# Second attention: stationary values, moving transposed weights, and the softmax division ahead of the transposes

## Chip, cores and metric

The kernel runs on one core of a Trainium2 chip. The metric is the time of one execution on the device in microseconds (us). The engines are PE (TensorE, matmuls), DVE (VectorE), ACT (ScalarE), POOL (GpSimd) and SP (SyncE, which issues DMAs). Each takes its instructions in program order, and they wait for each other by semaphores.

## What is computed

The reference is a two-layer trunk over 1024 tokens of 1024 values in float32: a differential attention, an MLP, shared keys and values from the stream, a sliding-window attention (the second attention) and another MLP. The change touches the second attention alone. It has 16 query heads in four groups; the four heads of a group share keys and values of 64 columns. Tokens are taken in chunks of 64, and a query sees its own chunk and the one before.

```python
def swa_sink_attention(h, w_q, q_g, sinks, w_o, k, v):
    q = (h @ w_q).reshape(b, s, B_KV_HEADS, B_GROUP, B_HEAD_DIM)
    q = rms_norm(q, q_g) * (B_HEAD_DIM ** -0.5)
    ...
    logits = jnp.einsum('bnqhgd,bnkhd->bnhgqk', qc, kb).astype(f32)
    logits = logits - slopes[None, None, :, :, None, None] * dist[None, :, None, None, :, :]
    ...
    p = jax.nn.softmax(jnp.concatenate([logits, sink], axis=-1), axis=-1)[..., :-1]
    o = jnp.einsum('bnhgqk,bnkhd->bnqhgd', p.astype(vb.dtype), vb)
    return o.reshape(b, s, B_Q_HEADS * B_HEAD_DIM) @ w_o
```

## The kernel before

Each engine has a program of its own, written out by hand. Products in full precision are made of high and low parts: a value is split into a rounded high part (ACT copies it) and the rest (DVE subtracts, `low`), and `three` multiplies high by high, high by low and low by high.

The second attention goes over four groups of heads (`g`), and in each over eight blocks of 128 queries (`s`). `steps` writes one such step for every engine, and step t = 8 g + s holds pieces of several blocks at once. On PE a step holds, in this order:
- the projection of the queries of the next block (`project`, 24 products of 256 columns). Ahead of its last six come `transpose_q`, the transposes of the queries of block t-1, and the transposes of the attention weights `pb` of block t-2 into the banks `trb` (four heads by up to two blocks of keys);
- the scores of block t-1 (12 products on half of the rows each);
- the values product of block t-2 into the bank `pv`: the transposed weights of one head and one block of keys are stationary, and the values `vb` move, high and low part side by side in 128 columns. That is 4 heads x 2 key blocks x 2 parts of the weights = 16 products, 8 for the first block of a group, which has one block of keys;
- two transposes of `osb`, the divided outputs of block t-3, into half a bank of `score`. ACT copies them to `oT`, which shares its memory with `xT` and bears that name in the trace.

DVE takes in a step: the low part of the transposed queries (`qTb_lo`), the low parts of the transposed weights (`wTb_lo`, one instruction per bank), the scores plus distances with their maxima (four custom instructions, L1761), three small instructions up to the negated maxima `nm_b` (L1770), the norms of the next query block (L1709 to L440), and last `den_b`, its reciprocal `rc_b`, the sum of the two halves of `pv` (`osum`, L1786) and the product with `rc_b` (`osb`, L1789).

ACT takes: `qTb_hi`, `wTb_hi` (one per bank), the squares and the copy of the projected queries, the exponentials of the four heads (L1289, after `nm_b`), the exponential of the sinks (`es_b`, L1291), and the copy to `xT`. POOL refines the reciprocal square roots of the norms, scales the queries (L874), and makes in the second step of each group the distances of its four heads (`bias_b`, L895). In step 6 of a group ACT and DVE also split the next projection's weights (`wb_hi`, `wb_lo`), in step 0 the group's transposed keys (`kTb_hi`, `kTb_lo`). The exponentials of block t-1 are made in step t, over 192 keys, and over 128 for the first block of a group.

The values come from an earlier projection. There ACT wrote their high parts and DVE the low ones, into `vb`.

## Time and profile before

| what | value |
|---|---|
| time, median of three runs | 2393.85 us (2392.53 to 2394.03) |
| profiled execution | 2394.06 us |
| its span in the profile | 2392.3 us |
| second attention, steps 1 to 34 | about 1395 to 1655 us of the span |
| mean granted clock of PE | 0.975 of full |

Times of rows are from the span's start. PE's matmuls overlap: a row's length runs to the end of the results, and the distance of two starts is what an instruction costs in a stream. On the other engines also the next instruction can start slightly ahead of the end of the one before. A wait names the engine and the instruction that ended it. PE stands for the matmuls and PEld for the weight loads beside them.

### The profile page before, as it was taken

The numbers are of one execution on the slowest core, as the hardware profiler recorded it, in microseconds if no ns is written. First come the engines' busy times: TensorE is split into PE (matmuls) and PEld (weight loads), VectorE is DVE, ScalarE is ACT, GpSimd is POOL, SyncE is SP. The second block draws the span as 40 slices with busy tenths as digits, with TensorE's granted clock in tenths as the row PEclk, the third lists the DMA queues.
The fourth block names the chain that finished last, engine by engine and source line by source line (L and its number), as shares of the span: only waits on it lengthen the run. The fifth ranks groups of instructions, "written<-read, shape, count | busy, mean of one in ns | idle before, by whom it ended". The sixth has DMA issues, their size and how long they took to land.

```text
span 2392.3 us, 36506 instructions
## 1 busy us (share of the span) xinstructions
PE 2231.4 (93%) x11916; PEld 1910.2 (80%) x11916; DVE 1591.2 (67%) x3173; ACT 1156.5 (48%) x2476; POOL 832.6 (35%) x1461
## 2 busy tenths in 40 slices
PE   6999899986999999999999889998999999899998
PEld 5888788884778888777788888887878888788777
DVE  5677677776376666677766457886576666776773
ACT  4455555553354555534444246664455545543342
POOL 2333222335462222323335245553552222332331
PEclk9999999997999999999999899997999999999999
DMA  6011000001324444744552200003334444763452
GB/s 194 28 28 28 27 27 27 1 19 36 124 87 150 146 145 146 281 156 157 176 176 89 71 19 19 18 1 96 120 102 145 145 148 159 257 237 97 136 178 84
DMA packets 186756, 255.86 MB, mean 107 GB/s; under 512 B 15072, under 2 KB 135904, under 8 KB 181984
## 3 DMA queue, kind: packets, MB, share of 16 engines
q1 hardware_dynamic: 186592, 253.82, 31.9%
q8 instruction: 86, 1.41, 0.2%
q14 instruction: 78, 0.64, 0.1%
HBM read 174.09 MB, written 79.69 MB: 106 GB/s over the span
## 4 chain that ended last, share of the span: by engine, by line
PE 66%; DVE 18%; issue 8%; ACT 5%; DVEq 1%; POOLq 1%; DMA 0%; POOL 0%; ACTq 0%; SPq 0%
PE score L1814 42%; PE trb L1814 13%; PE proj L1814 5%; PE pv L1814 4%; ACT p L946 3%; DVE xop L1324 3%; DVE p L1451 3%; DVE w_op L1324 1%; PE trb L2141 1%; DVE wa_lo L1324 1%; DVE p L1470 1%; DVE coef_a L1465 1%; DVE xT L1550 1%; DVE stat_m L1421 1%; DVE nm_a L1456 1%
## 5 line engine op out<-in xcount | busy, mean ns | idle before, releaser
L1814 PE MATMUL score<-xop,w_op 128*128 128x512 f32 x3840 | 895.0, 392 | 25.2 <-DVE xop L1324 11.3
L1814 PEld LDWEIGHTS score<-xop,w_op 128*128 128x128 f32 x3840 | 721.7, 189 | 185.4 <-issue 36.4
L788 POOL TENSOR_TENSOR w_quad<-w_quad,w_sum 128x512 f32<-128x512 f32 x64 | 99.5, 1555 | 809.5 <-DVE w_op L1324 809.5
L1814 PE MATMUL trb<-xop,w_op 128*128 128x512 f32 x1536 | 363.5, 392 | 4.9 <-DVE w_op L1324 2.0
L1814 PEld LDWEIGHTS trb<-xop,w_op 128*128 128x128 f32 x1536 | 288.5, 188 | 68.5 <-issue 5.2
L912 ACT ACTIVATE w_op<-w_quad 128x512 fp32r<-128x512 f32 (+1 forms) x336 | 216.2, 645 | 247.2 <-PE score L1814 165.6
L1324 DVE TENSOR_TENSOR w_op<-w_quad,w_op 128x512 fp32r<-128x512 f32 (+1 forms) x336 | 286.5, 856 | 43.5 <-ACT w_op L912 43.5
L1550 DVE TENSOR_TENSOR xT<-score,xT 128x512 f32<-128x512 f32 x160 | 109.8, 686 | 157.6 <-PE score L1814 150.5
L1814 PE MATMUL proj<-wa_hi,a_hi 128*128 128x384 f32 x480 | 166.0, 346 | 9.8 <-DVE v_parts L1325 5.3
L946 ACT ACTIVATE p<-p,nm_a,slopes 128x128 f32<-128x128 f32 (+7 forms) x124 | 106.5, 860 | 140.2 <-DVE nm_a L1456 140.1
L1814 PE MATMUL score<-a_hi,w_op 128*128 128x512 f32 x512 | 162.0, 397 | 3.8 <-DVE w_op L1324 3.8
L1814 PE MATMUL proj<-wa_hi,a_lo 128*128 128x384 f32 x480 | 161.0, 335 | 0.0
L1814 PE MATMUL proj<-wa_lo,a_hi 128*128 128x384 f32 x480 | 160.7, 335 | 0.0
L1324 DVE TENSOR_TENSOR xop<-xop 128x1024 fp32r<-128x1024 f32 x112 | 143.3, 1290 | 17.6 <-ACT xop L912 17.6
L912 ACT ACTIVATE quad<-score 128x512 f32<-128x512 f32 x96 | 57.3, 597 | 187.2 <-PE score L1814 179.0
L912 ACT ACTIVATE w_op<-w_sum 128x512 fp32r<-128x512 f32 x128 | 77.0, 627 | 107.7 <-PE score L1814 52.7
L448 POOL TENSOR_TENSOR chain_p<-rstd_qk 128x8 f32<-128x8 f32 x96 | 19.8, 206 | 312.4 <-DVE rstd_qk L440 303.0
L1814 PEld LDWEIGHTS score<-a_hi,w_op 128*128 128x128 f32 x512 | 98.2, 192 | 25.2 <-DVE w_op L1324 4.3
L912 ACT ACTIVATE xop<-xop 128x1024 fp32r<-128x1024 f32 x112 | 115.7, 1046 | 4.9 <-DMA xop<-u_dram 4.9
L1550 DVE TENSOR_TENSOR quad<-trb,quad 128x512 f32<-128x512 f32 x64 | 44.2, 690 | 109.4 <-PE trb L1814 74.4
L1814 PE MATMUL proj<-wb_hi,b_hi 128*128 128x256 f32 x320 | 98.3, 307 | 7.1 <-DVE wb_lo L1325 6.1
L1814 PE MATMUL pv<-v_parts,wT_hi 128*128 128x256 f32 x288 | 81.8, 314 | 21.6 <-DVE wT_lo L1324 21.5
(256 smaller groups left out, 4505.7 us busy)
## 6 DMA issues: line engine op xcount, KB each, us to landing
xop<-u_dram SPq DMA_DIRECT2D x112, 512.0 KB, 5.9
u_dram<-quad SPq DMA_DIRECT2D x32, 1536.0 KB, 9.6
w_quad<-in_mlp_w_up SPq DMA_DIRECT2D x64, 512.0 KB, 5.3
w_quad<-in_mlp_w_down SPq DMA_DIRECT2D x64, 512.0 KB, 5.0
wa_raw<-in_a_w_qkv SPq DMA_DIRECT2D x96, 128.0 KB, 2.4
quad<-xT_dram SPq DMA_DIRECT2D x32, 256.0 KB, 4.2
xT_dram<-xs SPq DMA_DIRECT2D x32, 256.0 KB, 2.8
u_dram<-quad SPq DMA_DIRECT2D x32, 256.0 KB, 3.8
```

The lines of the kernel that those rows point to most:

```text
L788: return pool.tensor_tensor(out, x, y, ALU.subtract)
L912: return nc.scalar.activation(out, in_, ACT.Copy, scale=scale)
L946: nc.scalar.activation(p[:, 0:keys], p[:, 0:keys], ACT.Exp, bias=nm_a[i][:, c:c + 1], scale=one(slopes, h), accum_out=ssum[par][:, c, s:s ...
L1324: return nc.vector.tensor_tensor(out, full, hi.bitcast(F32), ALU.subtract)
L1421: nc.vector.tensor_reduce(m, sq_a[:, :].rearrange("p (a d) -> p a d", d=HD), AX_X, ALU.add)\
L1451: nc.vector.tensor_tensor_reduce(out=p[:, 0:keys], in0=score[c][:, 0:keys], in1=dist_a[:, S - keys:S], scale=1.0, scalar=LOWEST, op0=ALU.a ...
L1456: nc.vector.tensor_scalar(nm_a[i][:, :], mx_a[i][:, :], one(slopes, h), -1.0, ALU.mult, ALU.mult)\
L1465: nc.vector.scalar_tensor_tensor(out=coef_a[:, :], in0=ssum[par][:, 0, s:s + 1], scalar=neg_lam[:, 0:1], in1=rcp_a[:, :], op0=ALU.mult, op ...
L1470: nc.vector.scalar_tensor_tensor(out=p, in0=p1s[i][:, 0:keys], scalar=coef_a[:, 0:1], in1=p, op0=ALU.mult, op1=ALU.add).then_inc(mixed, 1)
L1550: return nc.vector.tensor_tensor(out, a, b, ALU.add)
L1814: return nc.tensor.matmul(out, a, b, start=start, stop=stop, **kw)
L2141: last = nc.tensor.transpose(trb[b][:, P * j:P * (j + 1)], pb[s % 2][:, j, P * b:P * (b + 1)], ident[:, :])
```

## The change

- The values are kept as they come (`v_raw`, written by ACT). POOL makes from them, group by group and one block a step, `v_two`: the high part twice side by side in 128 columns, and the low part likewise (`two_values`).
- The values product turns round: `v_two` is stationary, and the transposed weights of all four heads move, 512 columns at once. Of the four combinations of parts three remain, so a block has six products (three with one block of keys). The output arrives transposed already: rows 0 to 63 and 64 to 127 hold the same 64 value columns, and ACT takes the even heads from the one half and the odd ones from the other, in two copies to `oT`. The transposes of outputs, `osum` and `osb` are dropped. The product takes turns between two banks.
- The softmax division moves from the outputs to the weights: DVE multiplies `pb` by `rc_b` in place ahead of the transposes.
- PE transposes and uses the weights of a block one step later (block t-3 in step t).
- The loops of the middle groups on PE are written out; on POOL the last group is.

```diff
@@ POOL
+            def two_values(b, g):
+                raw = v_raw[:, b, bass.ds(g * HD, HD)].unsqueeze(1).to_broadcast([P, 2, HD])
+                hi, lo = (v_two[:, b, i, :].rearrange("p (a d) -> p a d", d=HD) for i in range(2))
+                pool.tensor_copy(hi, raw)
+                pool.drain()
+                pool.tensor_tensor(lo, raw, hi.bitcast(F32), ALU.subtract).then_inc(v_made, 1)
...
                     q_norm(g * NB + s, s % 4)
+                    if not lag:
+                        for b in range(3 * s, min(3 * s + 3, NB)):
+                            pool.wait_ge(pb_free, NB + b + 1)
+                            two_values(b, 0)
+                    if s < 5 and lag:
+                        pool.wait_ge(pvb_ready, g * NB + (s - (3 if s < 4 else 4)))
+                        two_values(s + 3, g)
+                    elif s >= 5 and not last:
+                        pool.wait_ge(pvb_ready, g * NB + (s - 3))
+                        two_values(s - 5, g + 1)
@@ ACT
-                copy(vb[:, s, :, 0, :], proj_bank(NB + s)[:, 0:256].rearrange("p (a d) -> p a d", d=HD),
-                     row_r[:, s:s + 1]).then_inc(vb_hi_done, 1)
+                copy(v_raw[:, s, :], proj_bank(NB + s)[:, 0:256], row_r[:, s:s + 1]).then_inc(pb_free, 1)
...
-                        act.wait_ge(ot_ready, t - 2)
+                        act.wait_ge(pvb_ready, t - 2)
...
+                        for e in range(2):
+                            rows = slice(HD * e, HD * (e + 1))
+                            last = copy(oT[rows, bass.ds(g_o * 2, 2), P * o_t:P * (o_t + 1)],
+                                        pv_bank(o_t)[rows, :].rearrange("p (a e n) -> p e a n", e=2, n=P)[:, e, :, :])
+                        last.then_inc(ot_free, 1)
@@ DVE, between the low parts of the weights and the maxima
+                    if (s >= 2 or lag) and (proj_on or s < 2):
+                        lo = P if s == 2 else CH
+                        dve.wait_ge(expb_done, t - 1)
+                        nc.vector.tensor_tensor(den_b[:, :], sm_b[s % 2][:, :], es_b[s % 2][:, :], ALU.add)
+                        dve.drain()
+                        nc.vector.reciprocal(rc_b[:, :], den_b[:, :])
+                        dve.drain()
+                        e = pb[s % 2][:, :, lo:256]
+                        nc.vector.tensor_tensor(e, e, rc_b[:, :].unsqueeze(2).to_broadcast([P, GRP, 256 - lo]), ALU.mult)\
+                            .then_inc(pb_scaled, 1)
@@ DVE, after the norms: den_b, rc_b, osum and osb removed
@@ PE
-                            pe.wait_ge(expb_done, t - 1)
+                            pe.wait_ge(pb_scaled, t - 2)
...
-                        for j in range(GRP):
-                            for kc in kcs:
-                                v = vb[:, blk - 1 + kc, bass.ds(g_v, 1), :, :].rearrange("p a b d -> p (a b d)")
-                                for part in (wTb_hi, wTb_lo):
-                                    last = mm(pv[:, P * j:P * (j + 1)], part[:, kc, P * j:P * (j + 1)], v,
-                                              kc == kcs[0] and part is wTb_hi, kc == 1 and part is wTb_lo)
+                        terms = [(kc, v, w) for kc in kcs for v, w in ((0, wTb_hi), (0, wTb_lo), (1, wTb_hi))]
+                        for n, (kc, v, w) in enumerate(terms):
+                            last = mm(pv_bank(blk)[:, :], v_two[:, blk - 1 + kc, v, :], w[:, kc, :], n == 0, n == len(terms) - 1)
                         last.then_inc(pvb_ready, 1)
-                    if s >= 3 or lag:
-                        pe.wait_ge(osb_ready, t - 2)
-                        for a in range(2):
-                            last = nc.tensor.transpose(
-                                score[1][:, HALF + P * a:HALF + P * (a + 1)],
-                                osb[(s - 3) % 2][:, 2 * a:2 * a + 2, :].rearrange("p a d -> p (a d)"), ident[:, :])
```

DVE before, in a regular step, from the negated maxima of one block to the first maxima of the next (`ISA` is the custom instruction with the maximum):

```order
L1770 TENSOR_SCALAR nm_b<-mx_b 128x4
L1709 TENSOR_REDUCE stat_m<-sq_b 128x4
L1715 TENSOR_SCALAR chain_b<-stat_m,msq 128x4
L438 TENSOR_SCALAR chain_s<-chain_b 128x4
L440 TENSOR_SCALAR rstd_q<-chain_s 128x4
L1780 TENSOR_TENSOR den_b<-sm_b,es_b 128x4
L1782 RECIPROCAL rc_b<-den_b 128x4
L1786 TENSOR_REDUCE osum<-pv 128x256
L1789 TENSOR_TENSOR osb<-osum,rc_b 128x256
L1324 TENSOR_TENSOR qTb_lo<-score,qTb_hi 128x256
L1324 TENSOR_TENSOR wTb_lo<-trb,wTb_hi 128x512 x2
L1761 ISA pb,mx_b<-score,bias_b 128x192
```

DVE after, the same piece of a step:

```order
L1802 TENSOR_SCALAR nm_b<-mx_b 128x4
L1734 TENSOR_REDUCE stat_m<-sq_b 128x4
L1740 TENSOR_SCALAR chain_b<-stat_m,msq 128x4
L438 TENSOR_SCALAR chain_s<-chain_b 128x4
L440 TENSOR_SCALAR rstd_q<-chain_s 128x4
L1349 TENSOR_TENSOR qTb_lo<-score,qTb_hi 128x256
L1349 TENSOR_TENSOR wTb_lo<-trb,wTb_hi 128x512 x2
L1777 TENSOR_TENSOR den_b<-sm_b,es_b 128x4
L1779 RECIPROCAL rc_b<-den_b 128x4
L1782 TENSOR_TENSOR pb<-pb,rc_b 128x4x192
L1793 ISA pb,mx_b<-score,bias_b 128x192
```

`den_b` and `rc_b` moved from behind the norms to the place right ahead of the maxima, with a multiplication of 768 values per partition behind them.

ACT before, in a regular step, from the exponentials on:

```order
L1289 ACTIVATE pb,sm_b<-pb,nm_b 128x192 x4
L1291 ACTIVATE es_b<-esin_b 128x4
L912 ACTIVATE xT<-score 128x2x128
L912 ACTIVATE qTb_hi<-score 128x256
L912 ACTIVATE wTb_hi<-trb 128x512 x2
```

ACT after, the same piece:

```order
L1311 ACTIVATE pb,sm_b<-pb,nm_b 128x192 x4
L1313 ACTIVATE es_b<-esin_b 128x4
L935 ACTIVATE xT<-pv 64x2x128 x2
L935 ACTIVATE qTb_hi<-score 128x256
L935 ACTIVATE wTb_hi<-trb 128x512 x2
```

One copy of outputs between the exponentials and the high part of the queries has become two, over half of the partitions each.

## Rows read from the trace of the kernel before

**Rows 1.** The page's span, and its costliest group: line, operation, tiles, count, busy, mean ns.
```profile
span 2392.3 us, 36506 instructions
...
L1814 PE MATMUL score<-xop,w_op 128*128 128x512 f32 x3840 | 895.0, 392 | 25.2 <-DVE xop L1324 11.3
```

**Rows 2.** Stretches: us, PE, PEld, DVE, ACT, POOL busy, clock, DMA share, GB/s.
```profile
1520.00:1580.00 60.00, 56.71 (x499) 53.59 (x497) 48.10 (x182) 37.27 (x126) 30.60 (x117) 0.97 0.00 0
...
1640.00:1660.00 20.00, 17.63 (x72) 14.96 (x71) 10.46 (x26) 9.72 (x20) 2.18 (x3) 0.51 0.04 11
```

**Rows 3.** Timeline of PE over a regular step: start, length, engine, line, operation.
```profile
1483.97 0.33 PE L1814 MATMUL pv<-vb,wTb_hi 128*128 x1
...
1485.82 0.40 PE L2191 MATMUL score<-ident,osb 128*128 128x128 f32 x2
...
1485.97 0.36 PE L1814 MATMUL proj<-wb_hi,b_hi 128*128 128x256 f32 x1
...
1490.11 0.36 PE L1814 MATMUL score<-kTb_hi,qTb_hi 64*128 64x192 f32 x2
...
1491.04 0.33 PE L1814 MATMUL pv<-vb,wTb_hi 128*128 x1
```

**Rows 4.** Waits, 1400 to 1655 us: engine and line, awaited; total, times, longest.
```profile
ACT pb L1289 <- DVE nm_b L1770: 71.9, 29, 5.3
...
PE trb L2141 <- ACT es_b L1291: 8.3, 6, 4.0
```

**Rows 5.** Timeline of ACT, from one block's exponentials to the next ones.
```profile
1533.77 0.46 ACT L1289 ACTIVATE pb<-pb,nm_b 128x192 f32<-128x192 f32 x1 [2.20 <-DVE nm_b L1770]
...
1535.63 0.36 ACT L912 ACTIVATE xT<-score 128x256 f32 x1
1535.89 0.37 ACT L912 ACTIVATE qTb_hi<-score 128x256 fp32r<-128x256 f32 x1
1536.47 1.09 ACT L912 ACTIVATE wTb_hi<-trb 128x512 fp32r<-128x512 f32 x2 [0.21 <-PE trb L2141]
...
1540.49 0.46 ACT L1289 ACTIVATE pb<-pb,nm_b 128x192 f32<-128x192 f32 x1 [2.14 <-DVE nm_b L1770]
```

**Rows 6.** Timeline of DVE over the same step, and its end.
```profile
1537.10 1.29 DVE L1324 TENSOR_TENSOR wTb_lo<-trb,wTb_hi 128x512 fp32r<-128x512 f32 x2 [0.27 <-ACT wTb_hi L912]
1538.64 0.36 DVE L1761 CUSTOM_DVE_ANT_0 pb<-score,bias_b 128x192 f32<-128x192 f32 x1 [0.25 <-PE score L1814]
...
1541.53 0.15 DVE L1780 TENSOR_TENSOR den_b<-sm_b,es_b 128x4 f32<-128x4 f32 x1
...
1542.01 0.69 DVE L1786 TENSOR_REDUCE osum<-pv 128x256 f32<-128x512 f32 x1
1542.79 0.43 DVE L1789 TENSOR_TENSOR osb<-osum,rc_b 128x256 f32<-128x256 f32 x1
```

**Rows 7.** Timeline of ACT: first exponentials of blocks 8, 9 and 16.
```profile
1465.50 0.40 ACT L1289 ACTIVATE pb<-pb,nm_b 128x128 f32<-128x128 f32 x1 [2.02 <-DVE nm_b L1770]
...
1472.22 0.46 ACT L1289 ACTIVATE pb<-pb,nm_b 128x192 f32<-128x192 f32 x1 [2.22 <-DVE nm_b L1770]
...
1527.05 0.40 ACT L1289 ACTIVATE pb<-pb,nm_b 128x128 f32<-128x128 f32 x1 [2.00 <-DVE nm_b L1770]
```

**Rows 8.** Timeline of POOL and DVE at the stage's first maxima.
```profile
1397.70 2.33 POOL L895 TENSOR_TENSOR bias_b<-dist_b,slopes 128x256 f32<-128x256 f32 x4
...
1400.28 0.29 DVE L1761 CUSTOM_DVE_ANT_0 pb<-score,bias_b 128x128 f32<-128x128 f32 x1 [1.17 <-PE score L1814]
```

**Rows 9.** Timeline of POOL and DVE near the end of the stage.
```profile
1629.69 1.04 POOL L739 CAST a_hi<-xT 128x1024 fp32r<-128x1024 f32 x1
...
1630.87 2.34 POOL L741 TENSOR_TENSOR a_lo<-xT,a_hi 128x1024 fp32r<-128x1024 f32 x1
1630.90 2.34 DVE L1770 TENSOR_SCALAR nm_b<-mx_b 128x4 f32<-128x4 f32 x1
```

**Rows 10.** Chain of waits, 1640 to 1655 us: start, us, what.
```profile
1648.49 3.66 PE pv L1814 x16
```

More of the change, by code:

```diff
@@ L100, in plan_b @@
     for s in steps:
-        if (s >= 2 or has_lag) and (len(steps) == NB or s < 2):
+        if s >= 3 or has_lag:
             for b in range(2):
-                if b == 1 or s != 2:
+                if b == 1 or s != 3:
                     uses["p", s, b] = n[b]
@@ L248, in trunk @@
         qraw_b = [sb(f"qraw_b{i}", [P, 256], F32, scope) for i in range(4)]
-        osb = [sb(f"osb{i}", [P, GRP, HD], F32, scope) for i in range(2)]
+        pad_o = sb("pad_o", [P, 2 * 256], F32, scope)
         sq_b = sb("sq_b", [P, 256], F32, scope)
@@ L472, in qkv_bank, with pv_bank @@
             return pv if isinstance(h, int) and h < 0 and s % 2 == 0 else proj
+        def pv_bank(blk):
+            return (pv, bank[1][1])[blk % 2]
         def score_cols(j, lo):
@@ L875, in q_norm, with group @@
                     .then_inc(qb_normed, 1)
-            def group(g, lag):
+            def two_values(b, g):
[4 more added lines that the diff above has]
+                pool.tensor_tensor(lo, raw, hi.bitcast(F32), ALU.subtract).then_inc(v_made, 1)
+            def group(g, lag, last=False):
                 if lag:
@@ L898, in group @@
                     q_norm(g * NB + s, s % 4)
+                    if not lag:
[8 more added lines that the diff above has]
+                        two_values(s - 5, g + 1)
             group(0, False)
-            with pool.Fori(1, KVH) as g:
+            with pool.Fori(1, KVH - 1) as g:
                 group(g, True)
+            group(KVH - 1, True, True)
             pool.wait_ge(pb_ready, 6 * NB)
@@ L1732, in _ @@
             rsqrt_guess(dve, rstd_k[:, :, :].rearrange("p a b -> p (a b)"), chain_k, NB * KVH).then_inc(rstdb, 1)
-            for s in range(NB):
-                dve.wait_ge(vb_hi_done, s + 1)
-                low(vb[:, s, :, 1, :], proj_bank(NB + s)[:, 0:256].rearrange("p (a d) -> p a d", d=HD),
-                    vb[:, s, :, 0, :], row_r[:, s:s + 1]).then_inc(pb_free, 1)
             def steps(g, lag, proj_on, which, more=True):
@@ L2209, in _ @@
             steps(0, False, True, range(NB))
-            with pe.Fori(1, KVH - 1) as g:
+            for g in range(1, KVH - 1):
                 steps(g, True, True, range(NB))
```

48 lines of the change are left out of this document (14 added, 34 removed).

## Prediction

> **What bounds the kernel now.** I read first the span and the costliest groups [rows 1], then the stretches of the second attention [rows 2], because all edits lie there. Between 1520 and 1580 us PE works 56.7 of 60 us at full clock while VectorE has 48.1, ScalarE 37.3 and GpSimd 30.6: PE looks like the bound. The timeline of PE over one step [rows 3] confirms it for a regular step: from the first values product at 1483.97 to the next one at 1491.04 are 7.07 us, all of it matmuls but some 0.2 us. Of these the 16 values products take 1.85 us and the two output transposes 0.15 us.
>
> The waits of the other engines [rows 4] tell of a second bound close behind. ScalarE waits 71.9 us for nm_b, the negated maxima, and PE itself waits 8.3 us for the exponentials. So there is a loop: maxima (VectorE), exponentials (ScalarE), transposes (PE), copies of the high parts (ScalarE), low parts (VectorE), maxima of the next block. I call E the start of a block's exponentials. Where PE has less to do, E to E is 6.72 us, 1533.77 to 1540.49 [rows 5]. That is the loop alone, only 0.35 us under PE's 7.07 us.
>
> **The change on PE.** Products per block fall from 16 of 128 columns to six of 512. A 512-column product costs 895.0 us / 3840 = 0.233 us [rows 1], six are 1.40 us: 0.45 us less. The output transposes give 0.15 us. PE's regular step would be 7.07 - 0.60 = 6.47 us.
>
> **The change in the loop.** The order on VectorE puts the division (den_b, rc_b, and pb times rc_b over 4 x 192 values) behind the low parts of the transposed weights and ahead of the next maxima. Before, the division came after nm_b was out, where ScalarE was at its exponentials and nobody waited. Now the maxima, nm_b and so the next exponentials are queued behind it. I follow one step from E = 0 with the distances of rows 5 and 6:
> - the first copy of outputs starts at 1.86 (1533.77 to 1535.63). A copy lets the next one start 0.26 later (1535.63 to 1535.89); there are two now, since each handles 64 partitions but as many values per partition. So qTb_hi starts at 2.38, where it was 2.12;
> - the first wTb_hi follows 0.28 later, at 2.66. Before it started at 2.70, as it waited for PE's transposes, which waited for the exponentials. The transposes now need only a block scaled a step earlier, so that wait goes and pays for the second copy;
> - wTb_lo starts 0.63 later and takes 1.29 (1536.47, 1537.10) [rows 5, 6]: its end is at 4.58;
> - den_b and rc_b take 0.48 up to the next long instruction (1541.53 to 1542.01), starting 0.07 ahead of that end: the multiplication starts at 4.99;
> - its length is in no row. VectorE needs 0.43 us for 256 values per partition (1542.79) and 1.29 / 2 = 0.65 for 512. A line through both gives 0.87 for 768; the instruction reads both inputs from SBUF as the one of 0.43 does, and I take 0.95. The ends are 0.65 (no dearer than 512 values) and 1.29 (three times 0.43);
> - the maxima start 0.07 ahead of its end, at 5.87. The scores have been ready for a microsecond, and the old wait of 0.25 for them goes. From the maxima to E are 1.85 (1538.64 to 1540.49): the next E is at **7.72 us**.
>
> So the loop grows from 6.72 to 7.72 us and is longer than PE's 7.07 us before and its 6.47 us after. In a regular step the kernel loses 0.65 us, and all that PE gained turns into idle time of PE (7.72 - 6.47 = 1.25 us). PE isn't late itself: its next scores need the low part of q, which is there at 2.38 + 0.37 + 0.43 and some 0.1 for handing over, about 3.3 after E, and from the end of the values product (4.6 + 1.4 = 6.0) the 4.14 us from 1485.97 to 1490.11 [rows 3] end at 10.1, that is 2.4 after the next E. VectorE has the removed reduction (0.69) and multiplication (0.43) less, but that was time in which it would otherwise have waited.
>
> **One group of eight blocks** takes 61.55 us from E to E, 1465.50 to 1527.05 [rows 7]. Four regular steps lose 0.67 each, 2.7 in all. The step after the half block and the one with one transposed bank were loop-bound at 6.72 (1465.50 to 1472.22) and have only 128 columns to scale or one bank to split: +0.45 each, 0.9. The step in which the next projection's weights are split, and the one with the keys, were bound by VectorE's and ScalarE's queues, into which the 1.0 us of division falls nearly whole: +1.0 and +0.8. Sum +5.4 us a group, twice 5.4 for the middle groups.
>
> **The first group** has more. GpSimd makes v_two for three blocks ahead of the distances bias_b, which started at 1397.70 and ended at 1400.03, just ahead of the first maxima at 1400.28 [rows 8]. One v_two is a cast and a subtraction of 128 values: the subtraction lies under the 2.33 / 4 = 0.58 of 256 values, the cast between 0.1 (an eighth of 1.04) and 1.04 [rows 9]. I take 0.85 for both, three are 2.5 us: the first E moves by 2.3 us. Three more v_two stand ahead of the third query row and two ahead of the fourth. Nothing hidden would make it 5.1 us by the third block, all hidden 2.5; with what slack GpSimd has I get 3.6. The remaining steps of the group add 4.4 as above: +8.0 us. From the second group on one v_two a step (0.85 us) is covered by GpSimd's idle half.
>
> **The end.** The last group has no weights to split: 0.45 x 2 + 0.65 x 3, then two steps in which GpSimd's long instructions already hold up VectorE, +0.4 each: +3.6 us. After the last exponentials the clock is at its lower level (0.51 of full between 1640 and 1660 us) [rows 2]. There the values product took 3.66 us [rows 10], six of 512 columns at twice the 0.2 us take about 2.6; the reduction, its multiplication and the transposes go (0.69, 0.43, 0.5) and the division comes in (1.4), the second copy adds 0.3: about -1.2 us. The V projection loses one VectorE instruction a block that nobody waited for: nothing, between -0.5 and 0.
>
> **Sum**: 8.0 + 5.4 + 5.4 + 3.6 - 1.2 = +21.2 us. The profiled execution took 2394.06 us (span 2392.3, the rest around it), 0.2 over the median 2393.85 of the runs. That gives 2415.
>
> **A rule against the change.** Around 1630.9 a VectorE instruction on four values takes 2.34 us while GpSimd's subtraction of 2.34 us runs [rows 9]: the two exclude each other. The Trainium skill (SBUF — State Buffer, Who interferes with whom) states that a VectorE instruction with two SBUF inputs contends with a GpSimd instruction that reads SBUF, and that whichever comes second stands still until the first is through. The trace agrees that one of the two stands still, in that row. By that rule the new multiplication, which reads pb and rc_b from SBUF, would be open to GpSimd's work; rival 1 is what it would do here.
>
> **Rivals.**
> 1. *GpSimd holds the loop up.* GpSimd is busy half of the time [rows 2], with a scaling of 256 values (0.58, as in rows 8) and the new cast and subtraction (0.85) in each step. Where they fall beside the division or the small instructions ahead of nm_b, VectorE would stand still as in rows 9. If 0.3 us a step falls on the path, 31 steps add 9 us: 2424. For it: rows 9, and that GpSimd scales a row in the very part of the step where the division now stands. Against it: if the division starts first, it is GpSimd that waits, and nobody waits for it. 17%.
> 2. *The loop stays hidden and PE's gain counts* (the other side). The division costs the loop 5.87 - 4.58 = 1.29 us. Under 0.64 us (7.07 - 6.43) the kernel would gain in regular steps, and at nothing the loop is 6.43, PE's step 6.47, so 0.6 us a regular step is won: some 25 steps x 0.6 = 15, less 5 us of the first group, 2384. For it: the busy shares, PE being the busiest. Against it: VectorE's order, in which the division stands between the low parts and the maxima. 7%.
> 3. *It cancels.* Division at 0.65 us and the second copy free, so that the loop is 7.3 and the start hidden, less the gains where PE waits now: up to 2400, and 2394 if the steps at the boundaries gain. 5%.
> 4. *The clock falls.* PE idles 1.25 us a step. Between 1520 and 1580 us, where PE once waited that long, the granted clock was 0.97, but near the end, with waits of several us, 0.51. At that level 16 small products take 3.66 instead of 1.85 us [rows 10, 3], so PE's step would be about 12.9 us against 7.72: four such steps cost 21 us more, 2436. 5%.
>
> **How the numbers follow.** The forecast with its sizes (2407 to 2421) has 66%. The length of the multiplication alone moves it by 31 x 0.3 = 9 us down or 10 up. The range 2403 to 2427 holds the forecast and most of rival 1 and leaves out 2, 4 and most of 3, under 2 in 10. A measurement of this kernel can tell about 0.2% (5 us) from no change. Faster by more: 0.07, within: 0.05, slower: 0.88.
>
> **What would show it.** E to E at 7.5 to 7.9 us in regular steps. PE's wait for the scores' low part of q above 1 us a step. No ScalarE wait before qTb_hi. pb times rc_b at 0.9 to 1.0 us, right ahead of the maxima. The first exponentials 2 us later. Granted clock at 0.97 or above between 1460 and 1600 us. I would be wrong if PE stayed over 94% busy in the stage, if the multiplication took under 0.6 us, or if the values products ran longer than 0.3 us each.

## The result and the profile after

The changed kernel takes 2435.31 us (median; 2434.42 to 2437.67) against 2393.84: slower by a ratio of 1.0176 (95% interval 1.0158 to 1.0194). The profiled execution took 2435.71 us with a span of 2433.7, so its span is 41.4 us longer than that of [rows 1]. The forecast was +21.2, 2415 us, in a range that ended at 2427.

First the page of the changed kernel: span, busy time of the engines, and the group of [rows 1].

```profile
span 2433.7 us, 35766 instructions
...
PE 2232.5 (92%) x11552; PEld 1899.0 (78%) x11552; DVE 1587.6 (65%) x3133; ACT 1166.7 (48%) x2508; POOL 871.5 (36%) x1525
...
L1830 PE MATMUL score<-xop,w_op 128*128 128x512 f32 x3840 | 896.7, 392 | 24.9 <-DVE xop L1349 11.2
```

The MLPs' products didn't move (895.0 to 896.7 us). Next the stretch that answers to [rows 2], and the waits that answer to [rows 4], here from 1395 to 1700 us, the whole stage of the changed kernel.

```profile
1520.00:1580.00 60.00, 51.03 (x367) 46.20 (x368) 41.26 (x143) 30.84 (x104) 35.03 (x115) 0.90 0.06 18
```

```profile
ACT pb L1311 <- DVE nm_b L1802: 109.2, 32, 6.9
DVE qTb_lo L1349 <- ACT qTb_hi L935: 55.4, 28, 3.4
...
PE score L1830 <- DVE qTb_lo L1349: 33.1, 20, 7.5
```

In the same 60 us PE has 51.0 us busy where it had 56.7, and every engine but GpSimd works less: no engine is full, and a loop of waits is the bound. ScalarE's wait for `nm_b` went from 71.9 to 109.2 us, and PE now waits 33.1 us for the low part of the queries, 7.5 of them in one wait near the end of the stage.

One regular step of the loop, on ScalarE, VectorE, GpSimd and PE (timelines, as [rows 5, 6, 3]). E to E is 1581.61 - 1573.37 = 8.24 us.

```profile
1573.37 0.46 ACT L1311 ACTIVATE pb<-pb,nm_b 128x192 f32<-128x192 f32 x1 [3.66 <-DVE nm_b L1802]
...
1575.24 0.75 ACT L935 ACTIVATE xT<-score 64x256 f32 x2
1576.02 0.38 ACT L935 ACTIVATE qTb_hi<-score 128x256 fp32r<-128x256 f32 x1
1576.30 1.08 ACT L935 ACTIVATE wTb_hi<-trb 128x512 fp32r<-128x512 f32 x2
...
1581.61 0.46 ACT L1311 ACTIVATE pb<-pb,nm_b 128x192 f32<-128x192 f32 x1 [3.57 <-DVE nm_b L1802]
```

```profile
1576.92 1.29 DVE L1349 TENSOR_TENSOR wTb_lo<-trb,wTb_hi 128x512 fp32r<-128x512 f32 x2
...
1578.61 0.96 DVE L1782 TENSOR_TENSOR pb<-pb,rc_b 128x768 f32<-128x768 f32 x1
1579.49 0.35 DVE L1793 CUSTOM_DVE_ANT_0 pb<-score,bias_b 128x192 f32<-128x192 f32 x1
...
1580.79 0.46 DVE L1799 TENSOR_TENSOR mx_b<-mx_b,sinks 128x4 f32<-128x4 f32 x1
...
1581.41 0.16 DVE L1802 TENSOR_SCALAR nm_b<-mx_b 128x4 f32<-128x4 f32 x1
```

```profile
1578.76 0.87 POOL L456 TENSOR_TENSOR rstd_q<-rstd_q,chain_p 128x4 f32<-128x4 f32 x1
...
1580.77 0.46 POOL L887 TENSOR_TENSOR v_two<-v_raw,v_two 128x128 fp32r<-128x128 f32 x1 [0.15 <-issue]
```

```profile
1561.19 0.36 PE L1830 MATMUL score<-kTb_hi,qTb_hi 64*128 64x192 f32 x2 [1.43 <-DVE qTb_lo L1349]
...
1578.36 0.47 PE L1830 MATMUL pv<-wTb_hi,v_two 128*128 128x512 f32 x1 [0.24 <-DVE wTb_lo L1349]
...
1579.82 0.28 PE L1830 MATMUL proj<-wb_hi,b_hi 128*128 128x256 f32 x1
```

The multiplication takes 0.96 us and stands right ahead of the maxima, as forecast. Two things are longer than forecast. The two copies of outputs start 1.87 us after E and `qTb_hi` at 2.65, not 2.38: each of the two is 0.39 us ahead of what follows it, where the one copy before had been 0.26 ahead [rows 5]. And `mx_b`, four values, takes 0.46 instead of 0.16 us: beside it GpSimd's subtraction for `v_two` takes 0.46 us in the same moment. PE's values product is 1579.82 - 1578.36 = 1.46 us (forecast 1.40).

The step in which the next projection's weights are split is 13.40 us in the second group (E at 1517.98 and 1531.38) where it was 9.37. PE's wait there, and the granted clock around it (the third number from the end), first in the changed kernel:

```profile
1520.06 0.55 PE L1830 MATMUL proj<-wb_hi,b_hi 128*128 128x256 f32 x1 [3.09 <-DVE wb_lo L1350]
```

```profile
1516.00:1518.00 2.00, 0.97 (x3) 0.24 (x1) 1.81 (x12) 1.50 (x5) 1.32 (x4) 0.50 0.00 0
1518.00:1520.00 2.00, 0.00 (x0) 0.00 (x0) 1.38 (x6) 2.00 (x10) 0.38 (x2) 0.50 0.01 4
1520.00:1522.00 2.00, 1.94 (x9) 1.97 (x10) 2.00 (x6) 0.58 (x2) 1.35 (x5) 0.50 0.00 0
1522.00:1524.00 2.00, 2.00 (x11) 2.00 (x11) 0.69 (x2) 0.00 (x0) 1.16 (x6) 0.50 0.09 6
```

PE had waited 1.19 us for the low part of the queries and 0.52 us for that of the weights just before. Its clock was at the lower level (1.2 GHz) from 1516 on, ahead of the wait of 3.09 us, and stayed there up to 1525. In the kernel before the wait at this place was shorter, and the clock was at 0.60 and 0.54 for the two slices of 2 us behind it:

```profile
1501.77 0.39 PE L1814 MATMUL proj<-wb_hi,b_hi 128*128 128x256 f32 x1 [1.42 <-DVE wb_lo L1325]
```

The start of the stage, as [rows 8] (GpSimd, then VectorE), and the end, as [rows 10] (PE and ScalarE):

```profile
1398.87 0.29 POOL L885 CAST v_two<-v_raw 128x128 fp32r<-128x128 f32 x1
...
1401.40 2.33 POOL L907 TENSOR_TENSOR bias_b<-dist_b,slopes 128x256 f32<-128x256 f32 x4
...
1403.89 0.29 DVE L1793 CUSTOM_DVE_ANT_0 pb<-score,bias_b 128x128 f32<-128x128 f32 x1 [3.60 <-POOL bias_b L907]
```

```profile
1687.03 0.77 PE L1830 MATMUL pv<-wTb_hi,v_two 128*128 128x512 f32 x1 [3.77 <-DVE wTb_lo L1349]
...
1689.72 1.91 PE L2157 MATMUL trb<-ident,pb 128*128 128x128 f32 x8
...
1693.13 0.77 PE L1830 MATMUL score<-wTb_hi,v_two 128*128 128x512 f32 x1 [1.50 <-DVE wTb_lo L1349]
```

```profile
1684.96 1.09 ACT L935 ACTIVATE wTb_hi<-trb 128x512 fp32r<-128x512 f32 x2
```

Read from the exponentials' starts, with E1 to E32 for the 32 blocks, the difference of the two spans splits so:

| part | before | after | difference | forecast |
|---|---|---|---|---|
| before the stage (same code) | | | +1.2 | 0 |
| rest up to E1 | | | +2.4 | +2.3 |
| first group, E1 to E9 | 63.6 | 72.5 | +8.9 | +5.7 |
| second group, E9 to E17 | 61.5 | 71.8 | +10.3 | +5.4 |
| third group, E17 to E25 | 61.5 | 71.3 | +9.7 | +5.4 |
| last group, E25 to E32 | 54.4 | 61.2 | +6.8 | +3.6 |
| from E32 to the last copy of outputs | 11.5 | 14.5 | +3.0 | -1.2 |
| behind it | | | -0.9 | 0 |
| sum | | | +41.4 | +21.2 |

Outside E1 to E32 the times vary: GpSimd's `kn`, ahead of all that the variants below edit, starts between 1370.1 and 1378.1 us in their profiles, and what comes behind E32 takes 747.6 to 753.8 us. So E1 to E32 (241.1 us before, 276.9 after) is the sharper measure beside the whole time.

### The profile page after: what moved, and what is told of

It is laid out like the page before. It is cut to its first block, busy times and chain, and to the rows that moved or that the text cites. A ratio compares the mean times of both kernels' runs of the same rounds, so it can differ in the third digit from the quotient of the medians.

```text
span 2433.7 us, 35766 instructions
## 1 busy us (share of the span) xinstructions
PE 2232.5 (92%) x11552; PEld 1899.0 (78%) x11552; DVE 1587.6 (65%) x3133; ACT 1166.7 (48%) x2508; POOL 871.5 (36%) x1525
## 4 chain that ended last, share of the span: by engine, by line
PE 58%; DVE 19%; issue 9%; ACT 8%; DVEq 2%; DMA 2%; POOLq 1%; POOL 1%; ACTq 0%; SPq 0%
PE score L1830 39%; PE trb L1830 12%; PE proj L1830 3%; ACT p L969 3%; DVE p L1476 3%; DVE xop L1349 3%; PE pv L1830 2%; ACT pb L1311 2%; DVE w_op L1349 1%; DVE pb L1793 1%; DVE p L1495 1%; DVE coef_a L1490 1%; DVE wa_lo L1349 1%; DVE xT L1575 1%; DVE stat_m L1446 1%
## 5 line engine op out<-in xcount | busy, mean ns | idle before, releaser
L1830 PE MATMUL score<-xop,w_op 128*128 128x512 f32 x3840 | 896.7, 392 | 24.9 <-DVE xop L1349 11.2
L1311 ACT ACTIVATE pb<-pb,nm_b 128x192 f32<-128x192 f32 (+1 forms) x128 | 55.8, 437 | 109.2 <-DVE nm_b L1802 109.2
```

Source lines behind the costliest of these rows:

```text
L1311: nc.scalar.activation(pb[par][:, j, lo:256], pb[par][:, j, lo:256], ACT.Exp, bias=nm_b[par][:, j:j + 1], accum_out=sm_b[par][:, j:j + 1])
L1830: return nc.tensor.matmul(out, a, b, start=start, stop=stop, **kw)
```

## Experiments

Each starts from the changed kernel. The division means `den_b`, `rc_b` and pb times rc_b. A regular step is below one of the two between the third and the fifth block's exponentials of a group (7.07 us before, 8.22 in the changed kernel), read in the two middle groups. The kernel before, run again beside the variants, had medians of 2394.45 to 2396.14 us, up to 2.3 over the 2393.84 above. The ratios are to those runs. Differences to the changed kernel's 2435.31 are less sure by as much.

**The division behind the negated maxima** (the one part that the loop was said to suffer from, moved):

```diff
@@ DVE
-                    (division, between the low parts and the maxima)
...
                             .then_inc(nmb_ready, 1)
+                    (division)
                     if proj_on and (s < NB - 1 or more):
                         norms(t + 1, s + 1)
```

> The changed kernel with the division (den_b, rc_b, pb times rc_b) right behind nm_b on VectorE, ahead of the norms, instead of ahead of the maxima. Theory 1 (the division lies in the loop from exponentials to exponentials): the division then runs beside the exponentials, 1.3 us leave the loop, E to E in regular steps falls from 8.23 to 6.7 to 7.0 us, and the kernel from 2435 to 2385 to 2397 us. Theory 2 (the later stage of the pipeline, PE or the lower clock holds the step): E to E stays above 7.9 us and the kernel within 8 us of 2435.

Measured: 2403.46 us, ratio to the kernel before 1.0028 (1.0013 to 1.0043). Regular steps are 6.75 to 7.1 us, E1 to E32 is 241.8 us: 35.0 of the stage's 35.7 us are gone. The place of the division carried most of the loss. The whole time came out above the expected 2385 to 2397. Its span is 9.7 us over that of the kernel before, of which only 0.7 lies between E1 and E32; 2.1 lie ahead of `kn`, 2.4 from `kn` to E1 (the start, below) and 4.5 behind E32, which these rows don't explain. Inside the stage the division isn't free yet: here the multiplication meets GpSimd's scaling of the queries. Timelines of VectorE, GpSimd and PE:

```profile
1554.90 0.96 DVE L1802 TENSOR_TENSOR pb<-pb,rc_b 128x768 f32<-128x768 f32 x1
1555.02 1.32 POOL L878 TENSOR_TENSOR qraw_b<-qraw_b,rstd_q 128x256 f32<-128x256 f32 x1
...
1556.40 0.43 PE L2140 MATMUL score<-ident,qraw_b 128*128 128x128 f32 x2
```

The scaling takes 1.32 us where it is 0.61 alone, and PE's transposes of the queries start right behind it; they wait for it seven times between 1420 and 1640 us, 7.9 us in all.

**No division at all:**

```diff
@@ DVE
                         nc.vector.tensor_tensor(den_b[:, :], sm_b[s % 2][:, :], es_b[s % 2][:, :], ALU.add)
-                        dve.drain()
-                        nc.vector.reciprocal(rc_b[:, :], den_b[:, :])
-                        dve.drain()
-                        e = pb[s % 2][:, :, lo:256]
-                        nc.vector.tensor_tensor(e, e, rc_b..., ALU.mult)
                             .then_inc(pb_scaled, 1)
```

> The changed kernel without the reciprocal and the multiplication of pb by rc_b (the softmax is not divided); den_b stays at its place and signals the transposes. It prices the two in the loop. Theory 1: 0.25 + 0.88 = 1.13 us less a step, E to E about 7.1 us, kernel 2398 to 2404 us. Theory 2: under 8 us less.

This kernel leaves the division out, so its results are wrong. Measured: 2395.19 us, ratio 1.0000 (0.9989 to 1.0011); regular steps 6.7 to 6.9 us, E1 to E32 234.8. The step fell further than expected (to 7.1): with the reciprocal and the multiplication went also most of the meetings of `mx_b` with GpSimd, which is 0.16 to 0.38 us in these steps. This puts the whole price of the division in its place at 276.9 - 234.8 = 42 us. The rest of the change is worth at most 6.3 us in the stage, as the kernel before did its division too. The step with the weights' split is 9.16 us here in the second group, with PE's wait for `wb_lo` at 1.90 us and its clock at 1.00: the whole growth of that step, from 9.37 to 13.40, goes with the division.

**The odd heads' copy on VectorE**, behind the norms, so that ScalarE has one copy ahead of `qTb_hi`:

```diff
@@ ACT
-                        for e in range(2):
+                        copy(oT[0:HD, ...], pv_bank(o_t)[0:HD, :]...).then_inc(ot_free, 1)
@@ DVE, behind norms
+                    if s >= 3 or lag:
+                        dve.wait_ge(pvb_ready, t - 2)
+                        nc.vector.tensor_copy(oT[HD:P, ...], pv_bank(o_t)[HD:P, :]...).then_inc(ot_free1, 1)
```

> The changed kernel with the copy of the odd heads' outputs on VectorE, behind the norms, where it waits for the high part of q. The copies are 0.39 us apart in the changed kernel, against the 0.26 in the prediction. Theory 1: 0.39 us a step leave the loop, E to E 7.8 to 7.9 us, kernel 2421 to 2426 us. Theory 2, or a copy that is hidden: no change beyond 2 us.

Measured: 2417.83 us, ratio 1.0092 (1.0076 to 1.0109); regular steps 7.4 to 7.7, E1 to E32 258.7. It gained 17.5 us, where 9 to 14 were expected. ScalarE's timeline of the one copy that is left, with E at 1563.76:

```profile
1565.63 0.36 ACT L937 ACTIVATE xT<-score 64x256 f32 x1
1565.89 0.36 ACT L937 ACTIVATE qTb_hi<-score 128x256 fp32r<-128x256 f32 x1
```

Alone, the copy on 64 partitions is 0.26 us ahead of the next, so `qTb_hi` starts 2.13 us after E instead of 2.65: 0.52 us are gone, not 0.39. The rest is that GpSimd's work has moved against VectorE's small instructions. In the second group `mx_b` takes 0.33 us in one regular step and 0.21 in the other, for 0.46: 8.22 - 0.52 - 0.13 = 7.57 and 8.22 - 0.52 - 0.25 = 7.45, measured 7.56 and 7.44. In the third group the subtraction for `v_two` (1570.98, 0.46 us) meets `nm_b` instead (1571.00, 0.47 for 0.16), and that step is 7.74. This kernel also shows what the clock costs. Two groups have the same code and nearly the same wait; PE (timeline) and clock (stretches), first of the second group, then of the third:

```profile
1516.00 0.36 PE L1838 MATMUL proj<-wb_hi,b_hi 128*128 128x256 f32 x1 [3.09 <-DVE wb_lo L1351]
...
1580.95 0.55 PE L1838 MATMUL proj<-wb_hi,b_hi 128*128 128x256 f32 x1 [3.36 <-DVE wb_lo L1351]
```

```profile
1516.00:1518.00 2.00, 2.00 (x16) 2.00 (x17) 2.00 (x6) 0.51 (x4) 1.30 (x5) 1.00 0.00 0
...
1581.00:1583.00 2.00, 2.00 (x9) 2.00 (x10) 2.00 (x6) 0.46 (x4) 1.26 (x6) 0.50 0.00 0
```

Where the clock stayed, the split step took 10.74 us, where it fell, 12.84: 2.1 us, of which 0.3 is the longer wait. The variant with the division behind the norms (below) has such a pair too, 9.62 and 11.88 us after waits of 3.48 and 3.69. In the one that joins it with two other edits the three waits are 3.34, 3.35 and 3.34 us and the steps 9.54 (clock at 1.00), 11.83 and 11.95 (at 0.50). One fall costs some 2 us here.

**GpSimd's v_two ahead of its norm steps**, so that it falls elsewhere than on `mx_b`:

```diff
@@ POOL, q_norm
                 pool.wait_ge(rstdb, t + 2)
+                if first:
+                    first()        # two_values of this step
```

> The changed kernel with GpSimd making v_two as soon as it has the next row's norms, ahead of its own chain of small instructions, so that the subtraction no longer meets mx_b (0.46 instead of 0.16 us there). The first group is as it was. Theory 1 with GpSimd's hold-up as a part of it: 0.3 us a step less, E to E about 7.9 us, kernel 2425 to 2430 us. If GpSimd's hold-up is by chance beside the path: no change beyond 2 us.

Measured: 2438.59 us, ratio 1.0177 (1.0160 to 1.0194); regular steps 8.1 to 8.2, E1 to E32 275.9. A miss: 2425 to 2430 was expected. `v_two` is out of the way, but `mx_b` mostly still takes 0.34 us, since the scaling of the queries has come into its place (GpSimd and VectorE, timeline):

```profile
1584.77 0.61 POOL L880 TENSOR_TENSOR qraw_b<-qraw_b,rstd_q 128x256 f32<-128x256 f32 x1
...
1585.07 0.34 DVE L1802 TENSOR_TENSOR mx_b<-mx_b,sinks 128x4 f32<-128x4 f32 x1
```

In one step `mx_b` is at 0.17 and the next small instruction, `esin_b`, takes 0.44 beside the scaling; that step is 8.22 us. Moving one instruction of GpSimd only chose another one to meet.

**The multiplication done twice** in its place, the second time by ones:

```diff
@@ DVE
+                        dve.drain()
+                        nc.vector.tensor_tensor(e, e, ones..., ALU.mult)
```

> The suspected cost doubled: in the changed kernel pb is multiplied twice ahead of the maxima, the second time by ones (the numbers stay the same). Theory 1 (whatever stands between the low parts and the maxima lies on the loop in full): a second multiplication of 0.96 us starting about 0.9 us behind the first makes every regular E to E 0.9 to 1.0 us longer, 9.1 to 9.2 us, and the kernel 26 to 32 us longer, about 2461 to 2468. Rival (PE or the clock sets the step of 8.2 us and the division hides behind it): E to E grows by under 0.4 us and the kernel by under 12.

Measured: 2460.60 us, ratio 1.0270 (1.0251 to 1.0289); 25 us over the changed kernel, just under the expected 26 to 32; regular steps 8.96. VectorE's timeline:

```profile
1584.95 0.96 DVE L1782 TENSOR_TENSOR pb<-pb,rc_b 128x768 f32<-128x768 f32 x1
1585.99 0.96 DVE L1784 TENSOR_TENSOR pb<-pb,ones 128x768 f32<-128x768 f32 x1
...
1588.17 0.16 DVE L1801 TENSOR_TENSOR mx_b<-mx_b,sinks 128x4 f32<-128x4 f32 x1
```

The second one starts 1.04 us later, and the step grows by 0.74: in this arrangement `mx_b` is back at 0.16 us, 0.30 less. 1.04 - 0.30 = 0.74. What stands between the low parts and the maxima lies on the loop in full in these steps.

**The start in another place:** GpSimd makes the first group's distances and all eight blocks of v_two ahead of its first query row.

```diff
@@ POOL, steps
+                if not lag:
+                    (four bias_b)
+                    for b in range(NB):
+                        pool.wait_ge(pb_free, NB + b + 1)
+                        two_values(b, 0)
                 for s in range(NB):
...
-                        for b in range(3 * s, min(3 * s + 3, NB)):
-                            pool.wait_ge(pb_free, NB + b + 1)
-                            two_values(b, 0)
```

> One part done in another place, the rest as in the changed kernel: GpSimd makes the first group's distances and all eight v_two ahead of the first query row instead of between its rows. It prices the start. Theory 1 (three v_two ahead of the distances move the first E by some 2.5 us and those behind hold up the next two rows): the first maxima no longer wait for the distances, the first E comes 2 to 4 us earlier after the start of the stage, E1 to E9 is 65 to 71 us instead of 72.6, the kernel 3 to 6 us shorter. Rival (the start is set by something else, the values' own projection or PE): the first E stays within 1 us of where it was and the kernel within 2 us.

Measured: 2427.94 us, ratio 1.0139 (1.0124 to 1.0154), 7.4 us under the changed kernel, where 3 to 6 were expected. Counted from GpSimd's `kn` ahead of the stage, E1 comes at 30.1 us instead of 32.4 (before: 30.0), so the three v_two cost 2.4 us there; E1 to E9 is 67.3 instead of 72.5, so those behind them cost 5.3 there. The second group is then 1.2 us longer than in the changed kernel, so that E1 to E32 gains 3.9 us.

**The division behind the norms**, the place where the old division of the outputs stood, still ahead of the weights' split:

```diff
@@ DVE
                         norms(t + 1, s + 1)
+                    (division)
```

> One part undone in another way: the division stands behind the norms of the next query block (where the old output division stood), no longer ahead of the maxima. It tells whether what the division costs is its place or its work. Theory 1 (the division costs only where the maxima wait behind it; and in the variant that put it ahead of the norms, the norms, GpSimd's refinement and scaling of the queries, and so PE's query transposes, came 1.4 us late): here nothing waits behind it but the low parts of the next step, so E to E is 6.5 to 6.8 us in a regular step, the long step at a group's boundary 9 to 10.5 us, E1 to E32 235 to 240 us (changed kernel 276.9, kernel before 241.1), the whole kernel 2388 to 2397. Rival (the extra block of lag, the added GpSimd work and the written-out loop cost by themselves): the stage stays at 242 or above and the kernel at 2400 or more.

Measured: 2413.77 us, ratio 1.0066 (1.0047 to 1.0084); regular steps 7.2 to 7.4, E1 to E32 255.1. A miss, and a telling one. The numbers are those of the rival (242 us or above, 2400 or more), but its cause, that lag, GpSimd's work and the written-out loop cost by themselves, is ruled out by the 234.8 us of the kernel without a division, which has all three. Timelines of VectorE and PE:

```profile
1567.24 0.96 DVE L1804 TENSOR_TENSOR pb<-pb,rc_b 128x768 f32<-128x768 f32 x1
...
1568.26 1.09 PE L2157 MATMUL trb<-ident,pb 128*128 128x128 f32 x8 [0.49 <-DVE pb L1804]
```

The extra step between division and transposes is none in time: PE's transposes of the next step come right behind the multiplication and wait for it, and behind them the high and low parts and the maxima. I read this as a second loop through the same engines, of 7.22 us.

**The same with the copy on VectorE and the early start:** this joins three of the edits above.

> Three parts changed together: the division behind the norms; VectorE takes the odd heads' copy of outputs (behind the division) and ScalarE only the even heads'; GpSimd makes the first group's distances and all eight blocks of v_two ahead of the first query row, in time in which it would idle. Theory 1: the loop loses the division (1.3 us), a copy on ScalarE (0.4) and is no longer the bound, PE's step of 6.47 us and the small instructions are: E to E 6.4 to 6.6 us, E1 to E32 230 to 236 us, the first E 2 to 4 us earlier than in the changed kernel, the kernel 2380 to 2390, that is under the kernel before. Rival 1 (GpSimd's and VectorE's long instructions meet wherever they stand and hold the loop): E to E 6.8 to 7.1, kernel 2393 to 2400. Rival 2 (PE's clock falls at the boundaries as often as now): the boundary step stays at 11 us or more.

Measured: 2408.65 us, ratio 1.0054 (1.0034 to 1.0073); regular steps 7.2 to 7.4 again, E1 to E32 255.2. Another miss: 2380 to 2390 was expected. The copy, worth 0.5 to 0.8 us a step in the other loop, is worth nothing in this one: it isn't on it. So a new theory: VectorE has no free place for the division. Ahead of the maxima it holds up the exponentials, behind the norms PE's transposes, and between both it delays the norms and meets GpSimd's scaling.

**The multiplication on ScalarE**, which waits for `nm_b` in every step:

```diff
@@ DVE, at the head of a step
+                    dve.wait_ge(expb_done, t - 1)
+                    (den_b)
+                    nc.vector.reciprocal(rc_b[:, :], den_b[:, :]).then_inc(rc_made, 1)
@@ ACT, behind the copy of the projected queries, ahead of the exponentials
+                        act.wait_ge(rc_made, t - 1)
+                        for j in range(GRP):
+                            e = pb[s % 2][:, j, (P if s == 2 else CH):256]
+                            last = copy(e, e, rc_b[:, j:j + 1])
+                        last.then_inc(pb_scaled, 1)
```

> One part moved to another engine: the multiplication of pb by rc_b is done by ScalarE, four copies with a scale, between its copy of the projected queries and the exponentials, where it waits 2.1 us for nm_b; VectorE makes only den_b and rc_b, at the head of its step, where it waits 0.6 us for the high part of the queries. Theory 2, formed after the division behind the norms came out at 7.22 us (the division has no free place on VectorE: ahead of the maxima it holds up the exponentials, ahead of the norms GpSimd's scaling of the queries, behind the norms PE's transposes of the weights, which wait 0.5 us for it): off VectorE it costs nothing, E to E is 6.5 to 6.75 us, E1 to E32 230 to 237 us, the kernel 2388 to 2397. Rival (any added work on the ring of engines costs, as ScalarE then has 5.9 us of work in a step): 6.9 to 7.4 us, the kernel 2402 or more.

Measured: 2394.72 us, ratio 0.9995 (0.9984 to 1.0006); regular steps 6.7 to 6.9, E1 to E32 236.1. It is within 1.3 us of the kernel without a division in the stage: with the multiplication off VectorE the division is nearly free.

**This with the copy on VectorE and the early start:**

> The same with two more parts: the odd heads' copy of outputs on VectorE behind the norms, and the first group's distances and v_two ahead of its first row. Theory 2: E to E 6.45 to 6.65 us, the first E 2 to 4 us earlier, E1 to E32 227 to 235 us, the kernel 2380 to 2391 and so under the kernel before (2394) for the first time. Rival (GpSimd's step of 6.1 us of work, held up by VectorE's copies, is the next bound): 6.7 to 6.9 us, the kernel 2392 to 2398.

Measured: 2379.10 us, ratio 0.9933 (0.9920 to 0.9947), the best of all; only this and the next are measurably under the kernel before. E1 to E32 is 222.0 us, the second group 57.9 (61.5 before). Both are better than the ranges expected (227 to 235 us, 2380 to 2391). Single regular steps are 6.0 to 6.9 us, 6.5 in the mean. ScalarE's and PE's timelines:

```profile
1544.82 1.15 ACT L942 ACTIVATE pb<-pb,rc_b 128x192 f32<-128x192 f32 x3
1546.74 0.46 ACT L1325 ACTIVATE pb<-pb,nm_b 128x192 f32<-128x192 f32 x1 [0.77 <-DVE nm_b L1808]
```

```profile
1544.77 0.47 PE L1843 MATMUL pv<-wTb_hi,v_two 128*128 128x512 f32 x1
...
1551.32 0.47 PE L1843 MATMUL score<-wTb_hi,v_two 128*128 128x512 f32 x1
```

ScalarE still waits 0.77 us for the maxima behind its multiplications. From one values product to the next PE needs 6.55 us and waits for nobody between them, with 7.07 before [rows 3]: here PE's gain counts.

**The division on VectorE right behind nm_b, with the copy and the early start:**

> Three parts: the division on VectorE right behind nm_b and ahead of the norms, the odd heads' copy on VectorE behind the norms, the first group's distances and v_two ahead of its first row. Theory 2: GpSimd's 6.1 us of work with its scaling held up 0.7 us by the multiplication is a ring of 6.75 us in regular steps, as without the other two parts, so 6.7 to 6.9; E1 to E32 236 to 242 us, the kernel 2394 to 2402. Rival (the copies on ScalarE were the bound there): 6.4 to 6.55 us and the kernel under 2391.

Measured: 2390.34 us, ratio 0.9977 (0.9964 to 0.9989); regular steps 6.7 to 6.8, E1 to E32 234.9. The steps are as expected; E1 to E32 and the whole are 1 and 4 us under their ranges, and the whole is where the rival (under 2391) had it. So this place on VectorE is the cheapest of the three tried, but the kernel is 11 us behind the version with ScalarE's multiplication, 13 between E1 and E32.

**The division behind the weights' split, in that step alone:**

```diff
@@ DVE
-                    (division)
+                    if due and s != NB - 2:
+                        divide()
...
                             wb_split(g + 3, 4)
+                    if due and s == NB - 2:
+                        divide()
```

> One part moved in one step of eight: where the next projection's weights are split (step 6 of a group), the division stands behind that split instead of ahead of the maxima; all other steps are as in the changed kernel. Theory 3 (the 13.4 us step at a group's boundary, 9.4 in the kernel before, is the division's 1.3 us ahead of wb_lo, and what PE's wait of 3.1 us for wb_lo does to the clock): PE waits 1.5 to 2.1 us for wb_lo, the granted clock stays at 1.00 in that stretch, the boundary step is 10.0 to 11.0 us, the step ahead of it 7.0 (8.2 now), regular steps stay at 8.22, and the kernel is 9 to 14 us shorter than the changed one, 2421 to 2426. Rival (the boundary is held by something else, such as the keys' split or ScalarE's split of the weights): the boundary step stays above 12.5 us and the kernel within 5 us of 2435.

Measured: 2429.27 us, ratio 1.0144 (1.0124 to 1.0165), 6.0 us under the changed kernel, less than the 9 expected. PE's wait for `wb_lo` falls to 1.67, 1.83 and 1.89 us, the split steps to 10.96, 12.04 and 11.05 (12.79, 13.40 and 13.00 in the changed kernel), the step ahead to 7.6. PE's timeline of the third group shows what was not foreseen:

```profile
1584.28 0.35 PE L1834 MATMUL proj<-wb_hi,b_hi 128*128 128x256 f32 x1 [1.89 <-DVE wb_lo L1350]
...
1588.31 1.09 PE L2161 MATMUL trb<-ident,pb 128*128 128x128 f32 x8 [1.30 <-DVE pb L1781]
```

Now the transposes wait 1.30 us for the division, which had to let the split go first. And the clock fell all the same in the second group (0.50 from 1516 to 1518 us), after a wait of 1.83 us, but not in the first and third. So moving the division behind the split gives back 1.4 to 2.0 us of this step. The kernel without a division gives back all of its +4.0. How the other 2 us divide between the transposes' wait, VectorE's queue and the clock, no variant separates.

## Why the forecast was right in direction and half in size

Two steps of the forecast failed: the loop's length, in the terms "two copies 0.26 apart" and "GpSimd is the one that waits" (point 2), and the sums of the boundaries and of the end (points 3, 5 and 6). The second kind is the larger.

1. *The loop becomes the bound, because the division stands ahead of the maxima*: shown. The variant with the division right behind `nm_b` gives back 35.0 us of the stage's 35.7, the one without it 42, and the doubled multiplication adds its full distance.
2. *The loop's length, 7.72 us*: too short by 0.52. The working took two copies at 0.26 us each; in a row they are 0.39 apart, 0.26 more for both. The other 0.27 is rival 1, which I had kept out of the forecast at 17%: GpSimd's subtraction beside `mx_b` in each regular step, at 0.3 us as priced. My reason against it ("if the division starts first, it is GpSimd that waits") holds for the multiplication, in the row at 1578.76, where GpSimd's small instruction takes 0.87 us. But it overlooked the small instructions behind the maxima. The length of the multiplication, on which the range was built, was right (0.96 for 0.95). The Trainium skill (SBUF — State Buffer, Who interferes with whom) says that of a VectorE instruction with two SBUF inputs and a GpSimd one that reads SBUF the second stands still until the first is through; these traces agree both ways, VectorE held at `mx_b` and GpSimd at its scaling (1.32 for 0.61 us). The prediction put that rule beside `nm_b` of [rows 9], but `nm_b` has one tensor input: instructions with one input were held as well, there and in the variant with the copy on VectorE (0.47 for 0.16).
3. *One group, +5.4*: +10.3 and +9.7. In the second group the steps by kind came to: half block and one bank +1.07 and +0.78 (forecast 0.45 each), the four regular ones +3.1 in all (2.7; 8.02 to 8.22 and 7.94 to 8.56 were bound by something else before and had less to lose), the one with the keys +1.3 (0.8), the one with the weights' split +4.0 (1.0). That last is the step of the forecast that failed most, 3.0 of the second group's miss of 4.9 us: I added the division to VectorE's queue there and didn't ask who waits for what is queued behind it. PE does, for `wb_lo`, 3.09 instead of 1.42 us, and its clock is at the lower level for some 10 us around that wait where it was for 4. Without the division the step is 9.16 us, so the division is its cause; which part of it comes by the clock is not separated. One fall costs some 2 us (12.84 against 10.74 in the same kernel).
4. *The clock*: rival 4 named the clock with 5% and 2436 us, the time that came out. It wasn't right: it had the clock low throughout the regular steps, where it is mostly at 1.00 (1560 to 1570 and 1574 to 1580 us) though PE waits over 1 us in each. Between 1515 and 1580 us it falls around the group's boundary and once more behind a wait of 1.74 us (0.53 and 0.62 from 1570 to 1574), in a step that was no longer for it (8.22 us). But the sign that I had named, 0.97 or above between 1460 and 1600 us, was missed: it is 0.90 from 1520 to 1580. The agreement of the time is chance.
5. *The start, +8.0*: +11.3 from `kn` to E9. The first E moved by 2.4 for 2.3. The early start gives back 2.4 and then 5.3 us, where the forecast had 1.3 for the later v_two.
6. *The end, -1.2*: +3.0. The values products are as priced (1693.13 to 1695.83, 2.70 us for six). What was left out is the added step between division and use: block 30's `wTb_hi` (1684.96) now stands on ScalarE behind the last exponentials and two copies, PE waits 3.77 us for its low part, and only then come transposes, parts and product of block 31, a second round at low clock. This is read from the trace; no variant of the order at the end was tried, so the cause of these 4.2 us stays open.
7. *PE's step, 6.47 us*: 6.55 in the version where PE is near its bound.

The range ended at 2427. It held the bounds of the one instruction that no row showed, and treated the sums of the boundaries as known, though they were the least worked out.

## What to carry to other kernels

When work moves ahead of another step on the same engine, follow each thing that was queued there to its waiter, above all in the rare steps at the boundaries of a loop: there sat the largest part of the miss (3.0 of 4.9 us in the second group). Look for the engine that waits longest in the loop and can do the work in that time: from the first exponentials to the last the same division cost 42 us with its multiplication on VectorE ahead of the maxima, and about 1 us with it on ScalarE, which waited anyway. A lag in steps isn't a lag in time: what is done at the end of one engine's step can be wanted at once by another's next.

## What the hardware showed that was not expected

- Two ScalarE copies in a row, the first on partitions 0 to 63 and the second on 64 to 127, are 0.39 us apart, and the next instruction comes 0.39 behind the second. The first one alone, with the same shape and view, is 0.26 ahead of the next, as a copy on 128 partitions is. So the second copy cost 0.52 us, twice what a copy seems to cost. Half the partitions aren't dearer by themselves; whether the change of start partition makes it wasn't tried.
- An instruction of VectorE with four values (`mx_b`) took 0.16, 0.34 or 0.46 us, depending on what GpSimd had begun beside it; `den_b` took 0.95 at a boundary beside GpSimd's `kn` (2.09 us for two instructions). `esin_b` and `nm_b` were held in the same way (0.44 and 0.47 for 0.16). Moving the one only brought the next into its place.
- The same code and nearly the same wait (3.09 and 3.36 us) left PE's clock at 1.00 in one group and at 0.50 in the next; with 1.83 us it fell once and with 1.67 and 1.89 it didn't. In the kernel before it fell behind a wait of 1.42, and in the changed kernel it was low ahead of its wait of 3.09. What PE had done before in each case is in the rows only as a share of busy time, so what decides it stays open; its price, some 2 us a fall in this step, is measured.
